# T and F of the scan's levels on the other half of the partitions, W and T products issued alternately

**Profile.** One profiled execution on the slowest core, in us unless ns is written; L12 is line 12 of the kernel. 1 busy time (PEld: TensorE's weight loads), 2 busy tenths in 40 slices (PEclk: granted clock), 3 DMA queues, 4 the chain that ended last, 5 costly groups with the idle time before them and its releaser, 6 DMA issues. The chain is left out here.

```text
span 5105.4 us, 121022 instructions
## 1 busy us (share of the span) xinstructions
PE 4042.4 (79%) x50797; PEld 3558.1 (70%) x50797; DVE 2900.2 (57%) x4723; ACT 1380.8 (27%) x1951; POOL 622.9 (12%) x618
## 2 busy tenths in 40 slices
PE   4898999951247887886788788798946999999993
PEld 2787778840136777775777777696736999999993
DVE  4101010049877777777777777573456666666664
ACT  3111111122421222222122221232313444444444
POOL 2000000000011211121121110261000111111110
PEclk8999999975668998898889899898967999999996
DMA  4222112211021111111011010573404766666765
GB/s 146 66 72 72 54 67 80 80 61 52 17 81 42 34 57 42 28 50 56 26 50 56 25 34 11 191 235 118 140 35 142 218 207 209 204 203 211 213 202 200
DMA packets 526622, 521.91 MB, mean 102 GB/s; under 512 B 61586, under 2 KB 470996, under 8 KB 521556
## 3 DMA queue, kind: packets, MB, share of 16 engines
q1 hardware_dynamic: 428852, 359.87, 22.3%
q0 software_dynamic: 21856, 80.75, 5.4%
q10 hardware_dynamic: 75456, 74.13, 4.6%
HBM read 394.29 MB, written 120.24 MB: 101 GB/s over the span
## 5 line engine op out<-in xcount | busy, mean ns | idle before, releaser
L1264 DVE TENSOR_TENSOR moe_w_lo<-moe_w_lo_whole,moe_w_hi 128x2048 fp32r<-128x2048 f32 (+1 forms) x258 | 453.5, 1758 | 263.3 <-ACT moe_w_hi L1442 187.7
L1385 PE MATMUL moe_h<-moe_xt_hi,moe_w_hi 128*128 128x256 f32 x2048 | 581.9, 284 | 14.9 <-DVE moe_xt_lo L1264 14.0
L1385 PE MATMUL moe_h<-moe_xt_hi,moe_w_lo 128*128 128x256 f32 x2048 | 580.7, 284 | 0.2 <-issue 0.2
L1385 PE MATMUL moe_h<-moe_xt_lo,moe_w_hi 128*128 128x256 f32 x2048 | 580.1, 283 | 0.0
L1385 PEld LDWEIGHTS moe_h<-moe_xt_hi,moe_w_hi 128*128 128x128 f32 x2048 | 393.2, 192 | 26.9 <-issue 22.8
L1385 PEld LDWEIGHTS moe_h<-moe_xt_lo,moe_w_hi 128*128 128x128 f32 x2048 | 393.3, 192 | 3.7
L1385 PEld LDWEIGHTS moe_h<-moe_xt_hi,moe_w_lo 128*128 128x128 f32 x2048 | 393.3, 192 | 1.1 <-issue 0.8
L912 PE MATMUL rwkv_b<-rwkv_sF,rwkv_sT 64*64 64x64 f32 x5760 | 253.2, 252 | 122.0 <-DVE rwkv_sF L711 105.5
L912 PEld LDWEIGHTS rwkv_b<-rwkv_sF,rwkv_sT 64*64 64x64 f32 x5760 | 235.0, 165 | 135.6 <-issue 133.6
L290 PE MATMUL lru_b<-lru_xc,lru_wbd 128*128 128x512 f32 (+1 forms) x160 | 72.3, 614 | 226.0 <-DVEq L360 225.4
L1428 ACT ACTIVATE moe_w_hi<-moe_w_lo_whole 128x2048 fp32r<-128x2048 f32 x128 | 243.4, 1902 | 0.1
(11 more groups left out here) (407 smaller groups left out, 10237.0 us busy)
## 6 DMA issues: line engine op xcount, KB each, us to landing
moe_w_lo_whole<-in_moe_w SPq DMA_DIRECT2D x387, 512.0 KB, 4.7
rwkv_raw<-scratch_rw SPq DMA_DIRECT2D x72, 387.0 KB, 3.7
scratch_gates<-pgt_row ACTq DMA_DIRECT2D x16, 1153.5 KB, 6.5
scratch_rw<-prw_row ACTq DMA_DIRECT2D x140, 129.0 KB, 3.8
rwkv_wm<-in_w_mod POOLq DMA_DIRECT2D x16, 1024.0 KB, 9.0
rest_modsum<-scratch_gates SPq DMA_DIRECT2D x64, 256.0 KB, 3.9
scratch_bv<-rwkv_kd ACTq DMA_DIRECT2D x72, 128.0 KB, 2.1
scratch_y<-rwkv_y ACTq DMA_DIRECT2D x144, 64.0 KB, 2.4
```

Source lines behind the costliest of these rows:

```text
L1264: return nc.vector.tensor_tensor(x_lo, x, x_hi.bitcast(F32), ALU.subtract)
L1385: mm = nc.tensor.matmul(hb[ft % 2][m][:, 0:CAP], w_, x, start=(k == 0 and part == 0), stop=(k == KD - 1 and part == 2))
```

**Timings so far.**

| | before |
|---|---|
| time, median of 3 executions | 5108.56 us (5087.97 to 5113.92) |
| profiled execution: time / span | 5107.08 us / 5105.4 us |
| mean granted TensorE clock | 0.89 |
| TensorE matmuls busy | 4042.4 us (79%), 50797 records |
| VectorE busy | 2900.2 us (57%) |
| ScalarE busy | 1380.8 us (27%) |
| products of the levels, first to last | 1502.4 to 3193.3 us |

**Computes.**

```python
def step(s, inp):
    r_t, w_t, k_t, v_t, kk_t, a_t = inp
    sa = jnp.einsum('bhvk,bhk->bhv', s, -kk_t)
    s = (s * w_t[:, :, None, :] + sa[..., None] * (kk_t * a_t)[:, :, None, :]
         + v_t[..., None] * k_t[:, :, None, :])
    return s, jnp.einsum('bhvk,bhk->bhv', s, r_t)
```

**Modification.** T is made from a product of its own (Lt), written to the other half of the partitions; F's products write across too. A new function issues the products for W and T of a level alternately, so that they use all four 64x64 quarters of the array: from rows h to columns of the other half for W, from rows h to columns h for T. V waits until T0a has read bank 2.

```diff
--- before.py
+++ after.py
@@ -469,7 +469,7 @@
         level_names = []
         for m in LEVELS:
             level_names += [f"F{m}", f"W{m}"] + ([f"T{m}"] if m < 5 else [])
-        pe_scan = ["N", "L", "V", "La", "Lb", "Lk", "tB", "tK"] + level_names
+        pe_scan = ["N", "L", "Lt", "V", "La", "Lb", "Lk", "tB", "tK"] + level_names
         act_scan = ["V", "tB", "tK"]
         dve_scan = ["end", "W0a", "W0", "L", "T0a", "T0", "La", "Lb", "Lk"] + level_names
         for c in range(4):
@@ -696,7 +696,8 @@
                     D.did("W0", dve.tensor_tensor(blocks(W[u][:, :, :]), blocks(W[u][:, :, :]), unit, ALU.add))
                     PE[u].wait(dve, "L", it)
                     D.did("L", dve.tensor_tensor(four(L[u][:, :, :]), banked(bank[u][1]), masked("after"), ALU.mult))
-                    D.did("T0a", dve.tensor_tensor(four(T[u][:, :, :]), banked(bank[u][1]), masked("lev0t"), ALU.mult))
+                    PE[u].wait(dve, "Lt", it)
+                    D.did("T0a", dve.tensor_tensor(four(T[u][:, :, :]), banked(bank[u][2]), masked("lev0t"), ALU.mult))
                     D.wait(dve, "T0a", it)
                     D.did("T0", dve.tensor_tensor(blocks(T[u][:, :, :]), blocks(T[u][:, :, :]), unit, ALU.add))
                 for k, (x, dst, m) in enumerate((("La", La, "strict"), ("Lb", Lb, "nincl"), ("Lk", Lk, "incl"))):
@@ -904,13 +905,28 @@
 
         @block.tensor
         def _(pe):
-            def product(u, name, b, lhs, rhs):
+            def product(u, name, b, lhs, rhs, across=False):
 
                 n.apart(pe)
                 for k in range(8):
-                    for h in HALVES:
-                        mm = nc.tensor.matmul(bank[u][b][h, k * HD:(k + 1) * HD], lhs[h, k, :], rhs(h, k), start=True, stop=True)
+                    for h, other in zip(HALVES, HALVES[::-1]):
+                        to = other if across else h
+                        mm = nc.tensor.matmul(bank[u][b][to, k * HD:(k + 1) * HD], lhs[h, k, :], rhs(h, k), start=True, stop=True)
                 PE[u].did(name, mm)
+
+            def squares(u, m):
+
+                n.apart(pe)
+                f, tt = blocks(F[u][:, :, :]), blocks(T[u][:, :, :])
+                for k in range(8):
+                    cut = slice(k * HD, (k + 1) * HD)
+                    for h, other in zip(HALVES, HALVES[::-1]):
+                        w = nc.tensor.matmul(bank[u][W_BANK[m]][other, cut], tt[h, k, :], f[h, k, :], start=True, stop=True)
+                        if m < 5:
+                            v = nc.tensor.matmul(bank[u][T_BANK[m]][h, cut], f[h, k, :], tt[h, k, :], start=True, stop=True)
+                PE[u].did(f"W{m}", w)
+                if m < 5:
+                    PE[u].did(f"T{m}", v)
 
             def by(x):
                 return lambda h, k: blocks(x[:, :, :])[h, k, :]
@@ -954,7 +970,9 @@
                     DV[u].wait_pass(pe, it)
                     product(u, "N", 0, bB[u], by(decx[u]))
                     product(u, "L", 1, bA[u], by(kka[u]))
+                    product(u, "Lt", 2, bA[u], by(kka[u]), across=True)
                 for u in U:
+                    DV[u].wait(pe, "T0a", it)
                     product(u, "V", 2, blocks(rkv[u][:, 2]), unit)
                 for u in U:
                     DV[u].wait(pe, "W0a", it)
@@ -975,16 +993,14 @@
                     for u in U:
 
                         DV[u].wait(pe, "Lk" if m == 1 else f"T{m - 1}", it)
-                        product(u, f"F{m}", F_BANK[m], blocks(L[u][:, :, :]), by(W[u]))
+                        product(u, f"F{m}", F_BANK[m], blocks(L[u][:, :, :]), by(W[u]), across=True)
                     if m == 2:
                         prepare("za", nxt)
                     for u in U:
                         DV[u].wait(pe, f"F{m}", it)
                         if m == 1:
                             AC[u].wait(pe, "tK", it)
-                        product(u, f"W{m}", W_BANK[m], blocks(T[u][:, :, :]), by(F[u]))
-                        if m < 5:
-                            product(u, f"T{m}", T_BANK[m], blocks(F[u][:, :, :]), by(T[u]))
+                        squares(u, m)
                     if m == 1:
                         prepare("zw", nxt)
                     if m == 2:
```

**Predicted.** TensorE was taken to bound a round's first third, VectorE mostly the levels; 34 - 17 - 10 = +7 us, plus 5 us for imperfect side-by-side work, gave 5120 us, 8 times in 10 between 5098 and 5160.

**After the run.** Change in run time: +0.82%.

The changed kernel takes 5144.19 us (median, 5142.9 to 5148.94), the kernel before took 5105.12 us in the runs beside it: ratio 1.0082, interval [1.0054, 1.011]. It is slower by about 40 us. The time lies inside the forecast range, but on its slow side, and the likeliest forecast ("no change to speak of") was not what came.

What follows compares the result with a forecast made beforehand.

Steps and rivals of the forecast that it cites:

- no change to speak of: Whole kernel: time within 0.5% of the kernel before, chance 0.60; 5120 us expected.
- The added product Lt costs 2 x 0.93 us a round, 34 us in all, on the path: First third of a round, bound by TensorE: one more product per unit, 1.87 us a round, 18 rounds, +34 us.
- V's wait for T0a should cost little: Start of a round: T0a of unit 1 is ready about when V of unit 0 ends; no us were added.
- In level 4 the wait for T goes, 17 us: Level 4: with W and T side by side VectorE's wait for T goes, 17 x 1.02 = -17 us; W's stays.
- The quarters work side by side: W and T products of the levels: on four quarters both are there after about the time of one.
- The rival that the forecast thought strongest: Level 4: quarters sharing rows don't run side by side, W comes 1.74 us later; about 5156 us; no chance of its own.
- The two rounds without preparation save 10 us: Levels 1 to 4 of the two rounds at TensorE's pace: some 1.2 us a level saved, -10 us.
- In levels 1 to 3 of the other rounds nothing comes back: Levels 1 to 3 of rounds that prepare another: VectorE is busy anyway, so no time is gained.
- 5 us for imperfect overlap: Whole kernel: 5 us added to the sum of +7 us for side-by-side work that is not perfect.

**Why the prediction was right in part and wrong in part.**

The main cause of the measured slowdown is the start of a round, where TensorE sets the pace. The change puts a product (Lt) and a wait there. With this part alone added to the kernel before, it took 5151.45 us against 5104.91, at least as much as with the whole change (5144.19). Lt's own time is the larger half: an identical product that nobody reads brought 5134.8 us, 1.95 us a round. V's wait for T0a, with what comes with it, is the smaller: with V moved behind La in the changed kernel, 5121.39 us. Elsewhere the change wins more than it loses: 18 us in level 4 and 10 in the chunks against 16 in levels 2 and 3.

- **The added product Lt costs 2 x 0.93 us a round, 34 us in all, on the path.** Right: with the unread product alone a round grew by 1.95 us and the kernel by 29.9. TensorE had no gap in which to hide it. Streaming the same columns in a quarter of the instructions changed this by 0.2 us at most, so it is the array's time.
- **V's wait for T0a should cost little.** This is the step that failed. The forecast had T0a of unit 1 ready about when V of unit 0 ends. But T0a of unit 1 is the last of four VectorE operations of that unit, behind five of unit 0, some 0.6 us each; in one round of the changed kernel it began at 1892.89 us and took 0.68, while V of unit 0 was through at 1892.87, and V of unit 1 waited 0.85 us. With the start alone changed a round lost 1.15 us more than with a product that is not waited for; with V behind La in the changed kernel a round won 1.70 us. That makes 18 to 27 us over 16 rounds that the forecast had set to nothing. TensorE's waits for T0a add up to 12.6 us of this in the changed kernel; the rest comes with it, or from an order that is better in its own right, which no run separates. With V behind La the kernel stays within 0.5% of the one before (ratio 1.0031), as the forecast had held likeliest.
- **In level 4 the wait for T goes, 17 us.** Right, though the forecast counted 17 rounds with such a wait and there are 16: level 4 fell from 12.51 to 11.39 us, 1.12 x 16 = 18 us; VectorE still waits 1.58 us for W and no longer for T.
- **The quarters work side by side.** Right: 116 matmul records in 1.70 us where there were 62. The rival that the forecast thought strongest, that they do not, did not happen. Its 5156 us is near the measured time by luck; the 14 us in it for W coming later don't follow from its own 0.6 us a round either, which gives some 10.
- **The two rounds without preparation save 10 us.** Mis-sized: their levels 1 to 4 fell from 25.3 to 23.1 us each, but level 5 grew from 3.85 to 4.66, so 3 us in both, and their start lost 1.3 us each.
- **In levels 1 to 3 of the other rounds nothing comes back.** Half right: nothing came back, but 16 us went. With half the time on W and T, TensorE was granted a mean clock of 0.74 in level 2 instead of 1.00. VectorE had waited for nothing there; now it waited 0.54 us a round for the products of W, which in the third round stood behind a preparation product that took 3.78 us where it had taken 1.99, and 0.26 us for the next F. Level 2 took 10.72 us in all rounds of the kernel before. In the changed one it took 10.72 to 11.16 us in the five rounds with a clock of 0.84 or 0.85 and 11.9 to 12.2 in the seven below 0.70; the other four (10.99 to 12.15 us at 0.72 or 0.73, 11.83 us at 0.90) show that the mean clock alone doesn't fix the time. With unread products in the gaps the clock was 1.00 and level 2 took 10.74 us. The Trainium skill says in Advanced Engine Details and Errata, Clock Domains, that the array's clock is gated to 1.2 GHz when idle; the trace agrees in direction, though TensorE was only less busy here, not idle.
- **5 us for imperfect overlap.** The forecast added them as an allowance. They stood for none of these and were too little.

The sum with the measured terms, for the 16 rounds that prepare another: +31 for Lt (1.95 x 16), +20 for the wait and what comes with it (the rest of the 51 us by which the start and level 1 grew), +16 for levels 2 and 3, -18 for level 4, -10 for the chunks = +39 us. The 10 us of the chunks appeared in part (0.43 us a round) with the unread product too, so that part is not won by the quarters; the cause of both parts stays open. All of these sums rest on one profiled execution of each kernel.

**What to carry to other kernels.**

An operand made anew cost its full price here, where the engine that makes it sets the pace, and what such an operand buys must be looked for in the same kind of place. Here the faster products sat in levels where the other engine was late anyway, so only one level in five could pay. When a buffer gets a new reader, count the reader's queue up to it for the last unit, not the first: one change of order was worth 23 us, more than all that the four quarters gave.

**What the runs showed of the hardware.**

- An engine made faster in a stretch that it doesn't bound slowed that stretch here: less busy, TensorE was granted the lower of its levels, 1.2 of 2.4 GHz, for parts of level 2 (0.65 on average in one round of 11.90 us, against 1.00 and 10.70 us before), and the products that VectorE needs next came later. With products for nobody in the gaps level 2 was back at 10.74 us, but the chunks took 1.01 us more in that kernel, for a reason that stays open.
- TensorE pauses inside products although nothing is waited for, here in the kernel before (timeline, TensorE):

```profile
1793.18 0.68 PE L912 MATMUL rwkv_b<-rwkv_sF,rwkv_sT 64*64 64x64 f32 x16
...
1796.21 1.01 PE L912 MATMUL rwkv_b<-rwkv_sF,rwkv_sT 64*64 64x64 f32 x16 [2.35 <-issue]
```

  In seven rounds, every second one, GpSimd's queue loads two blocks of 1 MB; the kernel before pauses so in level 1 in six of these, and in none of the other rounds. In the records of the instruction queue, 16 KB arrive about every 256 TensorE records (loads and matmuls), and around the pause shown the next block came only after 442. That the loads delay the instructions is what this suggests; no run tested it. The pause moved from level 1 into the start in six rounds when 64 more records per unit stood ahead of it, and in six of seven rounds stayed in level 1 when 16 did.
